# Dilated attention: the prompt's steps interleaved with the samples' sequences

## The edit

The two attention loops become one of 9 rounds. Round n turns the weights of sequence n-1 and of prompt step 2n-1, scores prompt steps 2n and 2n+1 and sequence n, and multiplies with the values of prompt step 2n-1, sequence n-1 and prompt step 2n. The three samples' score banks 0 to 2 also take the turned weights of the same group, the prompt's scores and its turned weights share banks 3 (first query block) and 4, 5 (second), its result is in bank 6, and the samples' result and its turned form share bank 7. So a bank's scores wait until the turned weights before them are copied out. The prompt's score scratch has two buffers in place of three. The second key buffer lies in three pieces outside the prompt's scratch; its first load waits for the end of the query and key normalisation in place of the prompt's end, and is issued between the values of sequences 0 and 1. A key load is three DMAs in place of two. The hunks left out only follow the moved banks and semaphore counts.

```diff
--- before.py
+++ after.py
@@ -84,6 +84,7 @@
 assert all(sum(n for h, _, n in ROLL_PIECES if h == g) == SWA_OLD[g] for g in range(G))
 OLD_WORDS = OLD_BLOCKS * SWA_W
 NEAR_WORDS = 5 * SWA_W
+KEY_GROUPS = ((0, SWA_W), (SWA_W, NEAR_WORDS), (NEAR_WORDS, OLD_WORDS))
 
 
 SIDE = 3
@@ -277,17 +278,18 @@
 
         taken[0] = 0
         sw_q, sw_k, sw_v = area(12, T), area(12, T), area(3, G * SWA_W)
-        sw_sq, sw_s, sw_pT = area(4, T), area(3, G * TP), area(2, 6, P)
+        sw_s, sw_sq, _, sw_pT = area(2, G * TP), area(4, T), area(4 * SWA_W - 4 * T), area(2, 6, P)
         sd_q = area(12, NS, 32)
         assert taken[0] <= 2 * HIDDEN
-        sd_V0, sd_tok, sd_m, sw_m = area(SWA_W, at=2 * HIDDEN), area(P, at=2 * HIDDEN + 512), area(2, 8, at=2 * HIDDEN + 640), area(3, 4, at=2 * HIDDEN + 656)
-        sd_K = [area(OLD_WORDS, at=2 * HIDDEN + KD * T), area(OLD_WORDS, at=2 * 12 * T + 3 * G * SWA_W)]
-        sd_KT = [[k[:, a:b].rearrange("p (c k) -> p c k", c=4) for a, b in ((0, SWA_W), (SWA_W, NEAR_WORDS), (NEAR_WORDS, OLD_WORDS))]
-                 for k in sd_K]
+        sd_tok, sd_m, sw_m = area(P, at=2 * HIDDEN), area(2, 8, at=2 * HIDDEN + P), area(3, 4, at=2 * HIDDEN + P + 16)
+        hT_rest = [hT[:, k:k + 2, :].rearrange("p k t -> p (k t)")[:, 0:SWA_W] for k in (4, 6)]
+        sd_K = [[area(4, w // 4, at=2 * HIDDEN + KD * T + a) for a, w in ((0, SWA_W), (SWA_W, 4 * SWA_W), (NEAR_WORDS, 4 * SWA_W))],
+                [hT_rest[1].rearrange("p (c k) -> p c k", c=4), area(4, SWA_W, at=2 * HIDDEN + SWA_W),
+                 area(4, SWA_W, at=2 * 12 * T + 3 * G * SWA_W + 2 * G * TP)]]
         sd_PT = area(12, P, at=2 * HIDDEN + KD * T + OLD_WORDS)
         values_old = nc.alloc_sbuf_tensor_at("values_old", [P, OLD_BLOCKS - 1, SWA_W], F32, offset=place_ring_hi)
         sd_V = (ring[:, 0:2, :].rearrange("p a (b x) -> p (a b) x", b=4), values_old[:, :, :])
-        sd_V0 = (sd_V0, ring[:, 3, 1344:1344 + SWA_W])
+        sd_V0 = (hT_rest[0], ring[:, 3, 1344:1344 + SWA_W])
         sd_S = (ring[:, 3, 1024:1344], ring[:, 2, 1024:1536], ring[:, 2, 1536:2048])
         sw_o = hT[:, 0:4, :]
 
@@ -518,11 +520,12 @@
             def old_keys(n):
 
                 if n == 1:
-                    sp.wait_ge(sem("swp_out"), 4)
+                    wait_norm(sp, "swa_norm", "done", 24)
                 if n >= 2:
                     sp.wait_ge(sem("swd_scored"), G * (n - 1))
-                for name, a, b in (("near", 0, NEAR_WORDS), ("far", NEAR_WORDS, OLD_WORDS)):
-                    sp.dma_start(sd_K[n % 2][:, a:b], A["keys_turned"][n, :, a:b]).then_inc(sem(f"keys_{name}_landed{n % 2}"), 16)
+                for g, (a, b) in enumerate(KEY_GROUPS):
+                    sp.dma_start(sd_K[n % 2][g], A["keys_turned"][n, :, a:b].rearrange("p (c k) -> p c k", c=4))\
+                      .then_inc(sem(f"keys_{'far' if g == 2 else 'near'}_landed{n % 2}"), 16)
 
             def old_values(n):
                 if n >= 2:
@@ -545,8 +548,8 @@
                 swa_out(u)
             sp.wait_ge(sem("unit_done"), UNIT0["swa_out"])
             old_values(0)
+            old_keys(1)
             old_values(1)
-            old_keys(1)
             for n in range(2, NS):
                 old_keys(n)
                 old_values(n)
@@ -863,7 +866,25 @@
                     copy_chunk("swa_v", u, t, sw_v[0:rows, t, u * 256:(u + 1) * 256], rows, 256)
                 if u + 2 < 6:
                     weights_hi("swa_v", u + 2)
-            prompt_attention(0, sw_s, sw_pT, sw_m, SWA_SCALE, lambda b: G * (b + 1))
+            def prompt_exp(j):
+
+                act.wait_ge(sem("pa_max"), j + 1)
+                w = G * (j % 2 + 1) * P
+                act.activation(sw_s[:, j % 2, 0:w], sw_s[:, j % 2, 0:w], ACT.Exp, bias=sw_m[:, j % 3, 1:2],
+                               scale=SWA_SCALE, accum_out=sw_m[:, j % 3, 2:3]).then_inc(sem("pa_exp"), 1)
+
+            def prompt_weights(j):
+
+                act.wait_ge(sem("pa_turned"), j + 1)
+                if j >= 2:
+                    act.wait_ge(sem("pa_pv"), j - 1)
+                flat = sw_pT[:, j % 2, :, :].rearrange("p b q -> p (b q)")
+                if j % 2:
+                    act.activation(flat[:, 0:512], bank[4][:, :], ACT.Copy)
+                    ins = act.activation(flat[:, 512:768], bank[5][:, 0:256], ACT.Copy)
+                else:
+                    ins = act.activation(flat[:, 0:384], bank[3][:, 0:384], ACT.Copy)
+                ins.then_inc(sem("pa_pT"), 1)
 
             def swa_exp(n, g):
 
@@ -878,15 +899,19 @@
                 act.wait_ge(sem("swd_P_turned"), G * n + 2)
                 if n:
                     act.wait_ge(sem("swd_pv"), n)
-                act.activation(sd_PT[:, 4:8, :], bank[6][:, :].rearrange("p (b r) -> p b r", b=4), ACT.Copy)\
+                act.activation(sd_PT[:, 4:8, :], bank[1][:, :].rearrange("p (b r) -> p b r", b=4), ACT.Copy)\
                    .then_inc(sem("swd_weights_mid"), 1)
 
             for n in range(NS + 1):
                 if n:
                     swa_weights(n - 1)
+                    prompt_weights(2 * n - 1)
                 if n < NS:
+                    prompt_exp(2 * n)
                     for g in range(G):
                         swa_exp(n, g)
+                    prompt_exp(2 * n + 1)
+                    prompt_weights(2 * n)
             act.wait_ge(sem("values_stored"), 48)
             mlp(1)
 
...
@@ -1248,49 +1273,59 @@
                         pe.wait_ge(sem("pa_pT"), at + i + 1)
                         values(i // 2, i % 2, i % 2).then_inc(sem("pa_pv"), 1)
 
-            def swa_scores(hd, b):
-                o = 64 * (hd % 2)
-                n = (b + 1) * P
+            def prompt_scores(j):
+
+                hd, b = j // 2, j % 2
+                o, n = 64 * (hd % 2), (b + 1) * P
+                if j >= 2:
+                    pe.wait_ge(sem("pa_pT"), j - 1)
                 for g in range(G):
-                    j = 4 * g + hd // 2
-                    dst = bank[2 * b + (g // 2 if b else 0)]
+                    x = 4 * g + hd // 2
+                    dst = bank[3 + b + (g // 2 if b else 0)]
                     col = (g % 2) * n if b else g * n
-                    mm = pe.matmul(dst[:, col:col + n], sw_q[o:o + 64, j, b * P:(b + 1) * P], sw_k[o:o + 64, j, 0:n],
+                    mm = pe.matmul(dst[:, col:col + n], sw_q[o:o + 64, x, b * P:(b + 1) * P], sw_k[o:o + 64, x, 0:n],
                                    start=True, stop=True)
-                return mm
-
-            def swa_values(hd, b, buf):
-                o, pair = 64 * (hd % 2), hd // 2
-                if b == 0 and hd % 2 == 0 and pair >= 2:
-                    pe.wait_ge(sem("swp_out"), pair - 1)
-                nb = G * (b + 1)
+                mm.then_inc(sem("pa_scored"), 1)
+
+            def prompt_turn(j):
+
+                pe.wait_ge(sem("pa_normed"), j + 1)
+                for x in range(G * (j % 2 + 1)):
+                    mm = turn(bank[3 + j % 2 + x // 4][:, (x % 4) * P:(x % 4 + 1) * P], sw_s[:, j % 2, x * P:(x + 1) * P], P)
+                mm.then_inc(sem("pa_turned"), 1)
+
+            def prompt_values(j):
+
+                hd, b = j // 2, j % 2
+                o, pair, nb = 64 * (hd % 2), hd // 2, G * (b + 1)
+                if j % 4 == 0 and pair:
+                    pe.wait_ge(sem("swp_out"), pair)
+                pe.wait_ge(sem("pa_pT"), j + 1)
                 for x in range(nb):
                     g, t = x // (b + 1), x % (b + 1)
                     v = sw_v[:, t, g * SWA_W + hd * 64:g * SWA_W + (hd + 1) * 64]
-                    mm = pe.matmul(bank[6 + pair % 2][o:o + 64, b * P:(b + 1) * P], v, sw_pT[:, buf, x, :],
-                                   start=x == 0, stop=x == nb - 1)
-                return mm
-
-            prompt_attention(0, sw_s, sw_pT, lambda b: G * (b + 1), swa_scores, swa_values)
-
-            pe.wait_ge(sem("swp_out"), 4)
+                    mm = pe.matmul(bank[6][o:o + 64, b * P:(b + 1) * P], v, sw_pT[:, j % 2, x, :], start=x == 0, stop=x == nb - 1)
+                mm.then_inc(sem("pa_pv"), 1)
+
             pe.wait_ge(sem("swd_queries"), 1)
             pe.wait_ge(sem("masks_ready"), 1)
             pick = mask[:, MASK["pick"]]
 
             def swa_score(n, g):
 
-                if g != 1:
-                    pe.wait_ge(sem(f"keys_{'far' if g else 'near'}_landed{n % 2}"), 16 * (n // 2 + 1))
+                if g == 0:
+                    pe.wait_ge(sem(f"keys_near_landed{n % 2}"), 32 * (n // 2 + 1))
+                if g == 2:
+                    pe.wait_ge(sem(f"keys_far_landed{n % 2}"), 16 * (n // 2 + 1))
                 if n:
-                    pe.wait_ge(sem("swd_exp"), G * (n - 1) + g + 1)
+                    pe.wait_ge(sem(("swd_weights_first", "swd_weights_mid", "swd_weights_last")[g]), n)
 
                 def rows(x):
                     return bank[g][32 * x:32 * x + 32, :]
 
                 w = P if g == 0 else 4 * P
```

(88 more changed lines are left out.)

## The program it belongs to

```python
def swa_project(h, w_qkv, qn_g, kn_g):
    n, l, _ = h.shape
    qkv = (h @ w_qkv).reshape(n, l, 3, N_SWA_GROUPS, SWA_HEADS, SWA_HEAD_DIM)
    q = rms_norm(qkv[:, :, 0], qn_g[:, None, :])
    k = rms_norm(qkv[:, :, 1], kn_g[:, None, :])
    return q, k, qkv[:, :, 2]
...
def band_attention(q, k, v, span):
...
    s = jnp.einsum('nbqhd,nbkhd->nbhqk', qb, kk).astype(jnp.float32) * SWA_SCALE
...
    s = jnp.where(valid[None, :, None], s, NEG)
    lse = jax.nn.logsumexp(s, axis=-1)
    p = jnp.exp(s - lse[..., None]).astype(v.dtype)
    o = jnp.einsum('nbhqk,nbkhd->nbqhd', p, vv).reshape(n, nb * SWA_BLK, h, d)[:, :l]
...
def merge_groups(outs, lses):
    wts = jax.nn.softmax(jnp.stack(lses, 0), axis=0)
    return jnp.einsum('gnlh,gnlhd->nlhd', wts.astype(outs[0].dtype), jnp.stack(outs, 0))

def swa_prompt(h, w_qkv, qn_g, kn_g, w_o):
    n, t, _ = h.shape
    q, k, v = swa_project(h, w_qkv, qn_g, kn_g)
    outs, lses, states = [], [], []
    for g, (w, r) in enumerate(SWA_GROUPS):
        o, lse = band_attention(dilate(q[:, :, g], r), dilate(k[:, :, g], r), dilate(v[:, :, g], r), w // r)
        outs.append(undilate(o, r, n))
        lses.append(undilate(lse, r, n))
        keep = min(w, t)
        states.append(jnp.stack([k[:, t - keep:, g], v[:, t - keep:, g]], axis=2))
    o = merge_groups(outs, lses).reshape(n, t, SWA_WIDTH)
    return o @ w_o, states

def swa_decode(h, bufs, w_qkv, qn_g, kn_g, w_o):
    n, s, _ = h.shape
    q, k, v = swa_project(h, w_qkv, qn_g, kn_g)
    outs, lses, states = [], [], []
    for g, ((w, r), buf) in enumerate(zip(SWA_GROUPS, bufs)):
        lb = buf.shape[1]
        kf = jnp.concatenate([buf[:, :, 0].astype(k.dtype), k[:, :, g]], axis=1)
        vf = jnp.concatenate([buf[:, :, 1].astype(v.dtype), v[:, :, g]], axis=1)
        idx = lb + jnp.arange(s)[:, None] - r * jnp.arange(w // r + 1)[None, :]
        valid = idx >= 0
        idx = jnp.maximum(idx, 0)
        kg, vg = kf[:, idx], vf[:, idx]
        sc = jnp.einsum('nshd,nskhd->nhsk', q[:, :, g], kg).astype(jnp.float32) * SWA_SCALE
        sc = jnp.where(valid[None, None], sc, NEG)
        lse = jax.nn.logsumexp(sc, axis=-1)
        p = jnp.exp(sc - lse[..., None]).astype(vg.dtype)
        outs.append(jnp.einsum('nhsk,nskhd->nshd', p, vg))
        lses.append(lse.swapaxes(1, 2))
        keep = min(w, lb + s)
        states.append(jnp.stack([kf[:, lb + s - keep:], vf[:, lb + s - keep:]], axis=2))
    o = merge_groups(outs, lses).reshape(n, s, SWA_WIDTH)
    return o @ w_o, states
```

## Where the time went without the edit

| | |
|---|---|
| time, median of 3 runs (lowest, highest) | 2075.35 us (2073.24, 2079.86) |
| the profiled execution's own time, its span | 2081.37 us, 2079.5 us |
| mean granted TensorE clock | 0.945 |
| TensorE matmuls busy | 1913.9 us (92%) |
| VectorE, ScalarE busy | 1115.5 us (54%), 773.4 us (37%) |
| DMA traffic, mean rate | 409.25 MB, 197 GB/s |
| chain that ended last: PE, DVE, SPq, DMA | 74%, 9%, 7%, 4% |

### Profiler output for the unedited kernel

The page is one execution under the profiler, slowest core; times in us unless marked ns, Lnnn a source line. Parts: engine busy times, 40 slices in busy tenths (PEclk is TensorE's granted clock), DMA queues, the critical chain, the costliest instruction groups (busy, mean ns, idle before and its releaser), DMA issues.

```text
span 2079.5 us, 32429 instructions
## 1 busy us (share of the span) xinstructions
PE 1913.9 (92%) x12730; PEld 1653.5 (80%) x12730; DVE 1115.5 (54%) x1841; ACT 773.4 (37%) x1503; POOL 50.4 (2%) x89
## 2 busy tenths in 40 slices
PE   5999999999998789999969999987789989789999
PEld 2876999989986557999828999853479988679999
DVE  4365554359834446544376544567646645365533
ACT  3312543235433224433224433343335544135422
POOL 0000000000000000000020000000000000000000
PEclk8999999999997999999979999997689999799999
DMA  9766666644350996656585555342045554038875
GB/s 350 271 229 223 225 221 212 220 149 138 125 225 17 384 356 212 229 203 227 197 317 194 187 184 174 128 148 91 1 133 193 187 181 149 21 127 279 305 276 188
DMA packets 228446, 409.25 MB, mean 197 GB/s; under 512 B 10402, under 2 KB 209314, under 8 KB 211154
## 3 DMA queue, kind: packets, MB, share of 16 engines
q1 hardware_dynamic: 224400, 342.39, 47.7%
q0 software_dynamic: 2480, 59.24, 7.5%
q10 hardware_dynamic: 1426, 5.65, 0.7%
HBM read 400.70 MB, written 60.54 MB: 222 GB/s over the span
## 4 chain that ended last, share of the span: by engine, by line
PE 74%; DVE 9%; SPq 7%; DMA 4%; issue 3%; ACT 2%; DVEq 0%; ACTq 0%
PE bank L1144 41%; PE bank L1053 12%; PE bank L1491 3%; PE bank L1119 3%; PE bank L1066 3%; DVE rstd L1761 3%; PE bank L1221 2%; SPq L583 2%; SPq L573 2%; DMA work<-in_ada_w 2%; DMA work<-in_keys_turned 1%; SPq L590 1%; SPq L580 1%; PE bank L1018 1%; PE bank L1270 1%
## 5 line engine op out<-in xcount | busy, mean ns | idle before, releaser
L1608 DVE TENSOR_TENSOR ring_lo<-ring,ring_hi 128x1024 fp32r<-128x1024 f32 (+1 forms) x324 | 380.1, 1213 | 333.7 <-ACT ring_hi L710 333.7
L710 ACT ACTIVATE ring_hi<-ring 128x1024 fp32r<-128x1024 f32 (+1 forms) x324 | 323.2, 1046 | 296.1 <-PE bank L1144 278.4
L1144 PE MATMUL bank<-hidden_hi,ring_hi 128*128 128x320 f32 x1024 | 318.8, 311 | 0.0
L1144 PE MATMUL bank<-hidden_hi,ring_lo 128*128 128x320 f32 x1024 | 316.4, 309 | 0.0
L1144 PE MATMUL bank<-hidden_lo,ring_hi 128*128 128x320 f32 x1024 | 316.3, 309 | 0.0
L1144 PE MATMUL bank<-h_hi,ring_hi 128*128 128x320 f32 x896 | 279.5, 312 | 0.1
L1144 PE MATMUL bank<-h_lo,ring_hi 128*128 128x320 f32 x896 | 276.2, 308 | 0.0
L1144 PE MATMUL bank<-h_hi,ring_lo 128*128 128x320 f32 x896 | 275.9, 308 | 0.0
L1144 PEld LDWEIGHTS bank<-hidden_hi,ring_hi 128*128 128x128 f32 x1024 | 192.2, 188 | 19.3 <-issue 19.3
L1144 PEld LDWEIGHTS bank<-hidden_lo,ring_hi 128*128 128x128 f32 x1024 | 192.3, 188 | 0.0
L1144 PEld LDWEIGHTS bank<-hidden_hi,ring_lo 128*128 128x128 f32 x1024 | 192.2, 188 | 0.0
(11 more groups left out here) (260 smaller groups left out, 3091.7 us busy)
## 6 DMA issues: line engine op xcount, KB each, us to landing
ring<-in_mlp_w SPq DMA_DIRECT2D x128, 1024.0 KB, 5.6
work<-in_ada_w SPq DMA_DIRECT2D x92, 1024.0 KB, 7.1
ring<-in_swa_w_qkv SPq DMA_DIRECT2D x18, 1024.0 KB, 5.1
out_swa_old<-in_state_swa POOLq DMA_DIRECT2D x16, 1008.0 KB, 6.7
ring<-in_conv_w_in SPq DMA_DIRECT2D x12, 1024.0 KB, 6.2
work<-in_keys_turned SPq DMA_DIRECT2D x8, 1280.0 KB, 12.5
work<-in_keys_turned SPq DMA_DIRECT2D x8, 1024.0 KB, 14.6
ring<-in_values_blocked SPq DMA_DIRECT2D x4, 2048.0 KB, 10.8
```

The costliest lines, as they stand in the source:

```text
L710: act.activation(ring_hi[:, place, part], ring[:, s, part], ACT.Copy).then_inc(sem("weights_hi"), 1)
L1144: mm = pe.matmul(bank[a % 4][:, 0:T], w[:, k, :], x(k), start=first and k == 0 and j == 0, stop=last and k == KD - 1 and j == 2)
L1608: dve.tensor_tensor(ring_lo[:, s, part], ring[:, s, part], ring_hi[:, place, part], ALU.subtract)\
```

## On the chip

New time over old: 0.9867, so faster.

The changed kernel takes 2048.22 us (median of 4 runs, 2045.63 to 2050.15) against 2074.78 us for the kernel before beside it. The ratio is 0.9867, 95% interval 0.9845 to 0.9889, so 23 to 32 us less. So a difference read from these two traces is larger than that of the medians, 26.6 us.

The account below looks back on a forecast made before the run. TensorE was taken to bound the interleaved stretch: about 108 us busy, 1 to 2 us hand-over wait in eight rounds and 5 us for first and last make 125 us, 31 us below 156; kernel 2045 us, range 2033 to 2060.

Parts of the forecast that it names:

- The size, 31 us: Saving on the stretch from last value-projection matmul to output projection: 156 us before less 125 us forecast, all on the path.
- Its first term: Whole stretch: TensorE's busy time weighted with the granted clock, about 108 us.
- Its second: Hand-over wait in each of eight rounds, as scores wait until weights are copied out: 1 to 2 us each, an estimate.
- Its third: First and last round of the interleaved loop: 5 us added, an estimate.
- The waits for keys: Samples' half of the kernel before: waits of about 15 us for keys on the chain.
- a floor of 101 us: Whole 156 us stretch: 41 MB moved at 402 GB/s gives a DMA floor of 101 us.
- The strongest way to be slower: Interleaved rounds: hand-overs and clock of 0.64 make each 20 us or more, stretch 164 us, kernel 2083 us; chance slower 0.03.
- one of two theories: Prompt's half with added matmuls: clock above 0.9 shortens it from 74 to 66 us, or hand-overs keep 73 to 76 us.

## Looking back

### Why the prediction was right, and which of its terms were off

The forecast was 2045 us (2033 to 2060); measured were 2048.2 us. Point by point:

- **The main cause: the loads of old keys and values no longer hold up TensorE.** The forecast said that the samples' half was limited by DMA and the prompt's half left DMA idle, so that spreading the loads under both would make TensorE the limit. With the loads of sequences 2 to 7 left out, the kernel in its old order took 2048.10 us (ratio 0.9873, 0.9844 to 0.9903), as much as the whole change saved (0.9867, 0.9845 to 0.9889); in the trace the samples' half fell from 82.1 to 60.8 us. Those 21.3 us are 16.0 us less idle time of TensorE and 5.3 us of matmuls that ran slower behind the waits. Left out of the changed kernel, the same loads gained no more than the runs' spread (0.9863, 0.9828 to 0.9898), and its rounds stayed at 13.8 us.
- **The interleaving is what hides them; the moved buffer alone is worth nothing.** With the second key buffer moved and loaded early but the two halves still one after the other, the kernel took 2074.43 us (ratio 1.0010, 0.9994 to 1.0025). A load that comes early only helps if the loads behind it can follow, and those wait for buffers that the samples' own work frees: in its trace the DMA engines were busy only 0.55 of the first 14.8 us of the samples' half, and the half took 82.4 us against 82.1. In the interleaved order a buffer comes free every 13.8 us from the start.
- **The size, 31 us.** By the profiled executions the stretch went from 156.3 to 126.9 us, 29.4 us less, and the forecast for it was 125 us. Its first term, TensorE's busy time times the granted clock, was put at 108 us and came to 109.57 x 0.95 = 104 us; the remaining 5.5 us of busy time, from matmuls at the lower clock (0.63 to 0.88 between 609 and 640 us), were in no term. Its second, 1 to 2 us of hand-over wait a round, was too large: the full rounds take 13.76 us with 13.21 us busy, so about 0.5 us. Its third, 5 us for the first and last round, was too small: TensorE was idle 12.3 us before the five full rounds began, 8.1 us of them before sequence 1's keys, and 2.3 us behind the five. The terms were off both ways and cancelled in the sum, and it is in part luck that the forecast for the stretch came within 2 us. The medians differ by 26.6 us, 4.4 us less than the 31 us.
- **The waits for keys were misread.** The forecast took the two key loads on the chain, 15.5 and 14.3 us, for waits of about 15 us. They are the loads' times from issue to landing. TensorE's own waits for keys in the samples' half were eight, 14.0 us in all, and none was longer than 3.2 us. The sum did not use the 15 us, so the forecast did not suffer by it.
- **The forecast let DMA set a floor of 101 us for the whole stretch and so took it as hidden everywhere. In the first two rounds it isn't.** At the start sequence 0's values, sequence 1's keys and the stores of the new keys and values come together, and DMA runs at 422 GB/s while TensorE waits 8.1 us for the keys. With the keys issued behind both sequences' values the wait was 12.9 us and the stretch 5.3 us longer in the trace. With the keys issued first it was gone, but 3.6 us of waiting for sequence 0's values took its place, and the stretch was 4.4 us shorter. By the times of the whole kernel (2054.31 and 2046.59 us, against 2048.22 us) neither is told from the changed kernel. A total of bytes over a rate says nothing about when the first of them are needed.
- **TensorE's clock was seen but not priced.** The granted clock was 0.75 in the prompt's half, where TensorE was busy 63.6 of 74.2 us. That is a mean of the clock's two levels: it was 0.50 (1.2 GHz) from 628 to 632 us, where TensorE had waited 1.7 us at 623.6 us, and 1.00 (2.4 GHz) from 653 to 660 us. Five more matmuls in each of its eight rounds, whose result nobody reads, brought it to 0.95, and the half took 66.4 us, where three traces without them have 70.8 to 74.2 us at clocks of 0.75 to 0.86; the kernel took 2065.29 us (ratio 0.9971, 0.9945 to 0.9996). The Trainium skill, "TensorE: Matmul & The Clock Gate", section "What's actually happening", says that the engine's clock is set by how busy it has been lately and that work releases the throttle; this trace agrees, from 0.75 to 0.95 by added work. The change gets the same in another way, since its full rounds run at 1.00. Of the 29.4 us, 17.4 us are in the records as the same matmuls running shorter, but part of that low clock stood behind the waits for DMA: in the samples' half the same matmuls were busy 63.4 us with the loads and 58.1 us without, in the same order. So these 5.3 us belong to the loads, and the clock is no second cause to be added in full. The other 12.1 us are mostly the prompt's matmuls and do not come from the loads. By the traces the 29.4 us are then 21.3 us of loads hidden and 12.1 us of clock, less 4.0 us more of other idle time, in which the new wait of 8.1 us stands.
- **What interleaving gives apart from DMA is small in the end, since the start takes most of it back.** Without the loads of sequences 2 to 7 the old order took 2048.10 us and the interleaved one 2044.75 us, and the stretch 131.6 and 125.9 us. The difference of 3.4 us in the medians lies within the intervals. The second stretch contains a wait of 7.2 us for sequence 1's keys and the first none for any load; without it the difference would be 12.9 us, an estimate. It shows in the rounds: 8.5 us for the prompt and 7.1 us for a sequence in the old order, 15.6 us together, against 13.8 us interleaved. Put end to end, the prompt's half with its idle time filled (66.4 us) and the samples' half without loads (60.8 us) make 127.2 us, as long as the changed kernel's stretch; such a kernel was not run. A pair of rounds in these two costs 7.60 + 7.14 = 14.7 us.
- **The strongest way to be slower did not come.** The fear was that fewer banks and one order on each engine would make each round 20 us. Banks shared by scores and turned weights cost little: a full round took 13.8 us, and in five of them all of TensorE's waits for another engine sum to 2.7 us, all of them for ScalarE's copy of the prompt's turned weights.

What stays open: the old order without loads is 25 us faster by the medians, of which its trace shows 21.3 us in the samples' half; its prompt's half was also 3.4 us shorter at a clock of 0.86 instead of 0.75, with nothing taken out of it, and whether that is chance is not settled; another kernel with the same work in that half has 73.3 us at 0.79. So it is in part a coincidence that its time and the changed kernel's agree within 0.2 us: it had this shorter half, and the changed kernel had its wait for keys. Open too is how the 3 to 6 us between the two orders without loads divide between clock and filled waits, and how much of the 2 us ahead of the stretch and the 4 us behind it belongs to the change. The runs do not resolve these.

### What to carry to other kernels

When one stage waits for loads and the stage before it leaves the DMA engines idle, interleave the two so that buffers come free from the start; moving one buffer and its load ahead gives nothing if the loads behind it still wait. Leave the loads out of the old order to learn what hiding them can give before the work is reordered: here that one run took as long as the changed kernel, within the runs' spread, and its trace showed 21.3 of the 29.4 us. Then look at the first two rounds by themselves, where several first loads and stores are wanted at once.

### What the runs showed of the hardware

Added work shortened a stage: 40 matmuls that nobody reads (80 in the records), 11.2 us of TensorE's time, made the prompt's half 7.8 us shorter (4.4 us against the shortest trace without them), since the other matmuls fell from 63.6 to 49.0 us busy. I had expected the direction only as one of two theories.

One core alone moved 422 GB/s, loads from HBM and stores to it together, at the start of the changed kernel (616 to 625 us), and 402 GB/s of loads over 60 us of the kernel before, its 16 DMA engines busy all but 2% of the time. The Trainium skill, "DMA: Bandwidth & Descriptors", section "Bandwidth", has 425 GB/s for a 16 MB load on one core; the loads of this trace came within 6% of it. So the samples' half before ran near that rate, and what was left to gain was to start its transfers earlier.
